# Merged attention of a two-layer diffusion step: value products of the last unit first, then all transposes, then all scores of a later unit

## The edit

On all three engines the order in a step changes and nothing else; every operation remains. TensorE takes the value products of unit `u - 1` at the head of step `u`, then both transposes of unit `u`, then both scores of unit `u + 2`. VectorE takes both `finish` first, then both score reads, then `c_mid`. ScalarE copies both transposes before it takes the exponentials of unit `u + 2`.

```diff
@@ TensorE
                 for u in range(len(units)):
-                    turn(u)
-                    if u + 2 < len(units):
-                        scores(u + 2)
-                    c_turn(u)
-                    if u + 2 < len(cu):
-                        c_score(u + 2)
                     if u >= 1:
                         mixed(u - 1)
                         c_mixed(u - 1)
+                    turn(u)
+                    c_turn(u)
+                    if u + 2 < len(units):
+                        scores(u + 2)
+                        c_score(u + 2)
@@ VectorE
                 for u in range(len(cu)):
-                    if u + 2 < len(cu):
-                        prep(u + 2)
-                    if u + 1 < len(cu):
-                        c_mid(u + 1)
-                    if u + 2 < len(cu):
-                        c_prep(u + 2)
                     if u >= 1:
                         finish(u - 1)
                         c_finish(u - 1)
+                    if u + 2 < len(cu):
+                        prep(u + 2)
+                        c_prep(u + 2)
+                    if u + 1 < len(cu):
+                        c_mid(u + 1)
@@ ScalarE
                         S.give(a.activation(b_et[:, u % 2, i, 0:nk], ps[:, 0:nk], ACT.Copy))
-                    if u + 2 < len(cu):
-                        exps(u + 2)
                     nk = c_keys(cu[u][0])
                     for b0 in range(0, nk, 512):
...
                     if u + 2 < len(cu):
+                        exps(u + 2)
                         c_exp(u + 2)
```

## What the kernel has to compute

```python
# B: 8 query heads, 2 key heads, width 64, one sink logit for each head
s_loc = jnp.where(valid, einsum('bnqgrd,bnkgd->bngrqk', qb, kb) * scale, -inf)
s_ctx = einsum('bnqgrd,bpgd->bngrqp', qb, k_ctx) * scale
p = softmax(concatenate([s_loc, s_ctx, s_sink], axis=-1), axis=-1)
out = einsum('bngrqk,bnkgd->bnqgrd', p_loc, vb) + einsum('bngrqp,bpgd->bnqgrd', p_ctx, v_ctx)
# C: 4 heads of two softmax maps each, query width 32, value width 64, 640 keys
s = einsum('bqhcd,bkhcd->bhcqk', qi, k) * scale
p = softmax(s, axis=-1)
a = p[:, :, 0] - lam * p[:, :, 1]
out = einsum('bhqk,bkhv->bqhv', a, vf)
```

## The kernel as it stood

| what | value |
|---|---|
| time, median of 3 runs (lowest to highest) | 5256.97 us (5256.11 to 5258.43) |
| time of the profiled execution | 5254.67 us |
| its span | 5252.9 us |
| TensorE busy / VectorE / ScalarE / GpSimd | 4918.8 / 2883.0 / 1609.4 / 1221.0 us |
| granted TensorE clock, mean | 0.931 |
| attention, first layer, 337 to 550 us: TensorE busy, clock | 179.78 us of 213, 0.65 |
| second layer, 2950 to 3170 us: TensorE busy, clock | 184.41 us of 220, 0.66 |

### Profiler output for the unedited kernel

How to read it: one execution, slowest core, us unless ns; L and a number is a source line. 1 busy time by engine, 2 the same in 40 slices (tenths; PEclk the granted TensorE clock), 3 DMA queues, 4 the chain that set the end, 5 groups by cost and what they waited for, 6 DMA issues and landing times.

```text
span 5252.9 us, 71388 instructions
## 1 busy us (share of the span) xinstructions
PE 4918.8 (94%) x27494; PEld 4282.2 (82%) x27494; DVE 2883.0 (55%) x7150; ACT 1609.4 (31%) x2520; POOL 1221.0 (23%) x772
## 2 busy tenths in 40 slices
PE   8968789999999999999999686999999999999998
PEld 2946549999999998888829474599999999888887
DVE  1364632895555427777622746238945553377776
ACT  1134222333444422222211332223334443222222
POOL 0000000333222247422200000003332222574221
PEclk8966699999999999999999566999999999999999
DMA  6100011333444469888661001113334444698885
GB/s 262 58 8 1 34 60 52 123 121 113 159 164 157 158 212 310 299 294 296 218 232 58 8 1 57 53 52 120 121 113 157 164 158 166 224 310 298 298 294 206
DMA packets 275009, 812.58 MB, mean 155 GB/s; under 512 B 32008, under 2 KB 100104, under 8 KB 265224
## 3 DMA queue, kind: packets, MB, share of 16 engines
q1 hardware_dynamic: 190604, 525.10, 28.4%
q0 software_dynamic: 45056, 134.38, 7.4%
q10 hardware_dynamic: 39168, 151.01, 7.4%
HBM read 650.47 MB, written 159.91 MB: 154 GB/s over the span
## 4 chain that ended last, share of the span: by engine, by line
PE 90%; DVE 5%; DVEq 2%; ACT 1%; issue 1%; DMA 1%; SPq 0%; POOL 0%; ACTq 0%
PE sbank L489 11%; PE sbank L488 11%; PE sbank L490 11%; PE sbank L873 4%; PE sbank L876 4%; PE sbank L879 4%; PE vbank L873 4%; PE vbank L876 4%; PE vbank L879 4%; PE sbank L854 4%; PE vbank L514 3%; PE vbank L775 3%; DVE AR L919 2%; PE vbank L618 2%; PE vbank L554 2%; PE vbank L553 2%
## 5 line engine op out<-in xcount | busy, mean ns | idle before, releaser
L1747 POOL TENSOR_TENSOR UL<-AR,UH 128x1024 fp32r<-128x1024 f32 x256 | 626.5, 2448 | 3215.6 <-ACT UH L1519 3215.6
L488 PE MATMUL sbank<-HTH,UH 128*128 128x320 f32 x4096 | 1273.4, 311 | 15.2 <-POOL UL L1747 15.2
L489 PE MATMUL sbank<-HTL,UH 128*128 128x320 f32 x4096 | 1267.6, 309 | 0.0
L490 PE MATMUL sbank<-HTH,UL 128*128 128x320 f32 x4096 | 1267.4, 309 | 0.0
L488 PEld LDWEIGHTS sbank<-HTH,UH 128*128 128x128 f32 x4096 | 770.9, 188 | 15.5 <-issue 15.5
L489 PEld LDWEIGHTS sbank<-HTL,UH 128*128 128x128 f32 x4096 | 770.8, 188 | 0.0
L490 PEld LDWEIGHTS sbank<-HTH,UL 128*128 128x128 f32 x4096 | 770.5, 188 | 0.0
L1422 DVE TENSOR_SCALAR AR<-CON,AR 128x128 f32<-128x128 f32 x1024 | 320.8, 313 | 569.4 <-PE sbank L854 569.1
L1529 ACT ACTIVATE AR<-sbank 128x320 f32<-128x320 f32 x512 | 224.3, 438 | 1161.2 <-PE sbank L490 1161.1
L1710 ACT ACTIVATE VH<-AR 128x1024 fp32r<-128x1024 f32 x256 | 271.1, 1060 | 962.4 <-PE vbank L879 961.6
L1741 POOL DMA_INDIRECT AR<-in_v,AR x256 | 343.9, 1343 | 665.6 <-DVE AR L1315 626.3
(11 more groups left out here) (226 smaller groups left out, 7443.2 us busy)
## 6 DMA issues: line engine op xcount, KB each, us to landing
AR<-in_u SPq DMA_DIRECT2D x256, 512.0 KB, 3.2
AR<-in_v SPq DMA_DIRECT2D x256, 512.0 KB, 5.6
hidden<-AR ACTq DMA_DIRECT2D x256, 320.0 KB, 2.2
gates<-AR ACTq DMA_DIRECT2D x16, 4096.0 KB, 12.4
AR<-gates SPq DMA_DIRECT2D x64, 1024.0 KB, 8.3
AR<-hidden SPq DMA_DIRECT2D x256, 256.0 KB, 6.7
AR<-in_w_ada SPq DMA_DIRECT2D x24, 2048.0 KB, 8.4
AR<-in_w_in SPq DMA_DIRECT2D x14, 1472.0 KB, 6.2
```

The lines of the kernel that those rows point to most:

```text
L488: pe.matmul(ps, UH[:, b, k, :], HTH[:, k, cols], start=(k == 0), stop=False)
L489: pe.matmul(ps, UH[:, b, k, :], HTL[:, k, cols], start=False, stop=False)
L490: ins = pe.matmul(ps, UL[:, b, k, :], HTH[:, k, cols], start=False, stop=(k == KD - 1))
L1747: g.tensor_tensor(UL[:, b % 2, :, :], UR[b % 2], UH[:, b % 2, :, :].bitcast(F32), ALU.subtract)\
```

## Expected

TensorE was taken to bound the attention in the latent steps, with one hole in each. Some 35 us net from waits and 10 us from the clock, 45 off 5257, gave some 5212 us, range 5160 to 5246.

## Measured

Run time went down by 1.3%.

The changed kernel takes 5186.61 us (median of 4 launches, 5184.53 to 5194.79), against 5256.54 us before: 69.9 us less, a ratio of 0.9872 with a 95% interval of 0.9855 to 0.9889. Most lines behind the TensorE code have moved up by one or two: line 1076 before is 1075 after.

The account below looks back on a forecast made before the run.

Parts of the forecast that it names:

- The wait ahead of the value products: TensorE, latent steps, before B's value products: moving c_mid behind C's reads takes most of the 54.1 us hole, 1.7 us each.
- net of 1.1 us a step: Latent steps: hole removed less the 0.6 us that comes back, some 1.1 us off, 32 times: 35 us.
- The cost of scoring C right behind B: TensorE, latent steps: third and fourth banks of C's scores wait for VectorE's two reads of B, 0.6 us a step.
- The clock: TensorE after the hole: a shorter, split hole makes the clock fall less often, 0.3 us a step, 10 us.
- The way to a slower time: Attention loop: clock stays at 0.50 throughout, each step about half a microsecond more, near 5273 us; chance of slower 0.08.

## Review

### Why the prediction was right

**The main cause.** `c_mid`, in which VectorE joins the two maps of C, no longer stands between its reads of the two scores, so the bank that TensorE waits for comes free earlier. With that move alone on the old kernel the time fell by 101.1 us, from 5256.87 to 5155.77; with everything of the change except that move it rose by 30.7 us. The whole change is the sum: 101 gained, 31 given back, 70 measured.

**The wait ahead of the value products: right in kind, too large in size.** The forecast said that `c_mid`, 1.74 us long, delays the bank that TensorE waits for, and that most of the 54.1 us would go; its net of 1.1 us a step, after 0.6 for a cost that comes back, takes off the whole 1.7, 54 us in all. The way from VectorE's first read of B to the value products did become 1.73 us shorter in a step read on the timeline (2.50 us for 4.23). Over all 32 steps the wait fell by 37.6 us, to 16.5: some 0.5 us stayed in each step, because VectorE still reads B's two banks and C's first before the value products can start.

**The cost of scoring C right behind B: right, and nearly right in size.** The forecast put 0.6 us a step, 19 us, for the third and fourth bank of C waiting for VectorE's two reads of B. In the loops these scores (line 644) became 13.0 us longer in busy time and idled 3.0 us, 0.5 us a step. It did not say that the transposes of C had been the work that TensorE did meanwhile, nor that the lost filling would also cost clock: with `c_mid` moved, joining the scores on TensorE brought the time from 5155.77 to 5185.74 us, and putting the transposes of C back between them in the changed kernel brought it from 5186.61 to 5156.38, some 30 us both times. It also left out that the transposes of C now wait for the later `c_mid`, 4.0 us more than before.

**The clock: mechanism right, size far off. This is the term that was mis-sized.** The forecast added 10 us for a clock that falls less often. In the loops the busy time of TensorE fell by 25.3 us although line 644 grew by 13.0, so the other matmuls, the same as before, took 38 us less, at a clock of 0.74 and 0.69 in place of 0.65. With `c_mid` put back into its old place in the changed kernel the clock was 0.65 and 0.66, and these other matmuls took 2 us more than before. How strong this path is was shown by filling the hole of the old kernel with useless transposes, which frees nothing sooner: the clock rose to 0.80 and 0.82, and the time fell by 63.5 us.

The Trainium skill, "TensorE: Matmul & The Clock Gate", section "A second HAM failure mode: psum-queue depth-cycling", tells of a kernel that cycles through PSUM banks and idles briefly between groups of matmuls, so that the clock swings between its two levels and throughput suffers. The trace agrees: with a wait of 1.7 us a step the clock stood at a mean of 0.65 through the loops, and with the wait filled at 0.80 and 0.82.

**The sum.** 45 us were forecast as 35 from waits and 10 from the clock. In the profiled launch the loops gave 55.6 us: 37.6 from the wait, less 16 for the scores of C and 4 for the transposes of C, and 38 of busy time at the higher clock. The wait was put some 17 us too high and the clock 28 us too low, so that the total came out close in part by luck; with `c_mid` moved alone, where less is given back, the time fell out of the lower end of the stated range (5155.77 against 5160). The way to a slower time, 5273 us with a clock of 0.50 throughout, did not come about. With the new order and `c_mid` left in its old place the kernel did get slower, 5287.55 us, but by a longer wait (67.9 us) at a clock of 0.65 and 0.66, as before.

### What to carry to other kernels

Where an engine waits at the same place in each step for a PSUM bank, look on the engine that drains the banks for work that nobody waits for and that stands ahead of the drain; here moving it behind gave 101 us, while reordering the engine that waits cost 31. The Trainium skill, "Perfetto Trace Analysis", section "Identifying Performance Opportunities", says under its optimization strategy that a gap which keeps repeating can mean too little SBUF or PSUM for the next tile; here a gap of that kind went from 54.1 to 19.4 us with the same eight PSUM banks, by `c_mid` moved alone. Count a hole on TensorE twice, as its own length and as the slower clock of what follows, and keep between two groups of products that one engine must drain some work that needs neither, as the transposes of C were. A wait between matmuls of one group can hide in busy time: compare the busy time of the line, not only its idle time (13.7 against 26.7 us here).

### What the hardware showed that was not expected

Useless work on TensorE made the kernel faster: 256 transposes more, 63.5 us less. In the old kernel the clock fell from 1.00 to 0.50 in the second microsecond after TensorE had come back from a wait of 2.27 us, while it was busy. In the changed kernel it still fell in one step (from 0.97 to 0.50 at 415 us) after waits of only 0.19 and 0.53 us, with TensorE 0.70 busy in the window from 412 us and 0.58 in the next. With `c_mid` moved alone the wait of 0.63 us at 413 us was followed by nine windows of 1 us at 1.00, and the fall came at 423 us, behind the next such wait at 421 us. Which of these short holes brings it down and which does not was not settled by these runs.
